# x times g ahead of the squares for the second tile, its first group in single chunks, and two buffers for the states

## The edit

For the second tile alone (t == 1, first normalisation) each of the two square operations now also names the four x times g chunks of its half among what it reads, so that it comes behind them. The first group of the second tile is issued as eight single matmuls that each wait for one chunk, as that of the first tile was. The matmul that sums the squares of the second tile (`N1[1].S`) stands two groups later in TensorE's order. The states of prompt (`p`) and sample (`s`) each have a place of their own in SBUF; before, both were gathered in the same 272 bytes. The new helper `square` has a branch for VectorE that is not used here.

```diff
@@ make_ctx
+        so_o = so_at[tag]
         c.so = vf32(so_o, 68).rearrange("p (c n) -> p c n", c=4); pg.place(("so", tag), so_o, 272)
-    so_o = ARENA_BYTES - 320
+    so_at = {"p": ARENA_BYTES - 320, "s": ARENA_BYTES - 640}
@@ Norm.pre
+            then = [("H", HA[t], k) for k in range(KD)] if t == 1 and self.full else None
...
-                pg.op("act", lambda e, h=h, base=base: e.activation(out=SQA[:, base:base + 4 * n].rearrange("p (k n) -> p k n", k=4),
-                                                                    in_=xv[:, 4 * h:4 * h + 4, :], func=AF.Square),
-                      c_act(4 * n), reads=[("x", t, 4 * h + i) for i in range(4)], writes=keys)
+                def square(e, h=h, base=base):
+                    out, src = SQA[:, base:base + 4 * n].rearrange("p (k n) -> p k n", k=4), xv[:, 4 * h:4 * h + 4, :]
+                    if e is nc.vector:
+                        return e.tensor_tensor(out=out, in0=src, in1=src, op=ALU.mult)
+                    return e.activation(out=out, in_=src, func=AF.Square)
+                pg.op("act", square, c_act(4 * n), reads=[("x", t, 4 * h + i) for i in range(4)] + (then[4 * h:4 * h + 4] if then else []), writes=keys)
@@ zhold
-            b = zmm(t, kind, c, split=(t == 0 and i == 0))
+            b = zmm(t, kind, c, split=(t < 2 and i == 0))
@@ order of the program
     held = zhold(1, 0, 2)
+    zrun(0, 10, 12)
     N1[1].S()
-    zrun(0, 10, 14)
+    zrun(0, 12, 14)
     zflush(1, held)
```

## The program it belongs to

```python
def _rms(x, g):
    return x * lax.rsqrt(jnp.mean(x * x, axis=-1, keepdims=True) + EPS) * g

h = _rms(x, g_mix)
z = h @ w_in                     # 2048 columns: b | c | v | u, 512 each
a, new_conv = conv_mix(b, c, v)  # b * causal conv of 3 taps over c * v
m, new_pool = pool_mix(u)        # trailing means of 2, 4, 8, 16 rows, minus u, times w_pool
x = x + concat(a, m) @ w_out
f = relu(_rms(x, g_mlp) @ w_up)
x = x + (f * f) @ w_down
x = x + (p @ w_ple) * sigmoid(_rms(x, g_ple) @ w_ple_gate)
y = _rms(x, g_final)
# returned too: the last 2 rows of c * v and the last 15 rows of u, for the prompt and for each sample sequence
```

## The kernel as it stood

| what | value |
|---|---|
| time, median of 3 runs | 757.51 us (756.08 to 758.86) |
| profiled execution: its own time | 758.38 us |
| profiled execution: span of the slowest core (core 1) | 756.8 us |
| spans of cores 0 to 7 | 752.1, 756.8, 751.8, 755.0, 751.9, 754.9, 752.5, 755.4 us |
| busy: TensorE, VectorE, ScalarE, GpSimd | 96%, 66%, 42%, 29% |
| chain that ended last: TensorE, transfers, other | 90%, 6%, 4% |

### Its profile

How to read it: one execution, slowest core, us unless ns; L and a number is a source line. 1 busy time by engine, 2 the same in 40 slices (tenths; PEclk the granted TensorE clock), 3 DMA queues, 4 the chain that set the end, 5 groups by cost and what they waited for, 6 DMA issues and landing times.

```text
span 756.8 us, 12655 instructions; the slowest of 8 cores (751.8 to 756.8 us)
## 1 busy us (share of the span) xinstructions
PE 727.7 (96%) x4022; PEld 400.4 (53%) x4022; DVE 502.1 (66%) x870; ACT 317.7 (42%) x536; POOL 222.5 (29%) x242
## 2 busy tenths in 40 slices
PE   4889999999899999999999999999999999999994
PEld 2345555555455555555555555555555555555552
DVE  3578677887465666566566576666766766677644
ACT  3446526443672112112212236734534634845364
POOL 3437342751020000000000020223823643361644
PEclk9999999999999999999999999999999999999998
DMA  9996000025429334443233333333574893387502
GB/s 168 212 182 220 22 1 2 1 38 98 93 36 165 72 56 70 79 76 58 56 56 58 56 60 73 72 77 56 136 134 77 139 215 63 56 171 154 147 1 91
DMA packets 13825, 68.04 MB, mean 90 GB/s; under 512 B 1728, under 2 KB 3904, under 8 KB 8512
## 3 DMA queue, kind: packets, MB, share of 16 engines
q0 software_dynamic: 8064, 49.96, 37.9%
q1 hardware_dynamic: 5696, 17.27, 6.6%
HBM read 108.59 MB, written 8.59 MB: 155 GB/s over the span
## 4 chain that ended last, share of the span: by engine, by line
PE 90%; DMA 6%; issue 1%; ACT 1%; DVE 1%; POOL 1%; POOLq 0%; SPq 0%; DVEq 0%; ACTq 0%
PE ps L811 29%; PE ps L799 29%; PE ps L686 13%; PE ps L773 7%; PE ps L828 7%; DMA arena<-xt 3%; PE ps L821 2%; PE ps L613 1%; DMA arena<-w_in 1%; DMA st_p<-arena 1%; PE ps L600 1%; PE ps L760 0%; ACT arena L514 0%; POOL arena L577 0%; POOL arena L644 0%
## 5 line engine op out<-in xcount | busy, mean ns | idle before, releaser
L767 DVE TENSOR_TENSOR arena<-arena,ps 128x416 f32<-128x416 f32 x360 | 210.0, 586 | 45.4 <-PE ps L773 11.2
L811 PE MATMUL ps<-arena 128*128 128x416 bf16 x1280 | 236.3, 339 | 0.0
L799 PE MATMUL ps<-arena 128*128 128x416 bf16 x1280 | 233.4, 341 | 2.0 <-DVE arena L802 2.0
L799 PEld LDWEIGHTS ps<-arena 128*128 128x128 bf16 x1280 | 125.6, 98 | 105.2 <-issue 7.7
L804 ACT ACTIVATE arena<-arena 128x416 bf16<-128x416 f32 x160 | 86.5, 547 | 223.4 <-DVE arena L802 223.0
L811 PEld LDWEIGHTS ps<-arena 128*128 128x128 bf16 x1280 | 125.2, 98 | 100.5 <-issue 1.2
L802 DVE SCALAR_TENSOR_TENSOR arena<-ps,arena 128x416 f32<-128x416 f32 x160 | 94.1, 590 | 104.8 <-PE ps L799 93.7
L686 PE MATMUL ps<-arena 128*128 128x416 bf16 (+1 forms) x640 | 125.4, 347 | 6.5 <-DMA arena<-w_in 3.8
L686 PEld LDWEIGHTS ps<-arena 128*128 128x128 bf16 x640 | 63.3, 99 | 62.0 <-issue 14.1
L561 POOL TENSOR_TENSOR arena<-arena 128x416 f32<-128x416 f32 (+1 forms) x47 | 67.0, 1434 | 92.4 <-DVE arena L561 58.9
L514 ACT ACTIVATE arena<-arena 128x416 bf16<-128x416 f32 (+1 forms) x120 | 71.1, 635 | 15.7 <-PE ps L811 5.7
(11 more groups left out here) (76 smaller groups left out, 445.4 us busy)
## 6 DMA issues: line engine op xcount, KB each, us to landing
arena<-w_up POOLq DMA_DIRECT2D x19, 1024.0 KB, 9.3
arena<-w_down POOLq DMA_DIRECT2D x19, 1024.0 KB, 8.9
yt<-arena SPq DMA_DIRECT2D x19, 416.0 KB, 5.8
arena<-xt SPq DMA_DIRECT2D x8, 832.0 KB, 8.3
arena<-w_in POOLq DMA_DIRECT2D x8, 512.0 KB, 19.8
arena<-w_out POOLq DMA_DIRECT2D x2, 1024.0 KB, 42.0
arena<-w_gate POOLq DMA_DIRECT2D x1, 2048.0 KB, 18.0
arena<-xt SPq DMA_DIRECT2D x4, 432.0 KB, 7.4
```

The costliest lines, as they stand in the source:

```text
L767: pg.op("dve", lambda e: e.tensor_tensor(out=xs(t, d), in0=xs(t, d), in1=PS[b][:, 0:TS[t]], op=ALU.add), c_dve(TS[t]), reads=[("ps", b), ( ...
L799: pg.op("pe", [lambda e, k=k: e.matmul(PS[b][:, 0:TS[t]], lhsT=UPB[j % 2][:, k, c * 128:(c + 1) * 128], rhs=hs(t, k), start=(k == 0), stop ...
L811: pg.op("pe", [lambda e, i=i, j=j, w=w, k=k: e.matmul(PS[b][:, 0:TS[t]], lhsT=DNB[j % 2][:, k, d * 128:(d + 1) * 128], rhs=FT[w % NFT][:, ...
```

## Expected

TensorE was taken to bound the kernel, its matmuls 90% of the chain of waits. Front part 2.5 us plus states 3.7 (core 1) or 1.35 (core 3): slowest core gains about 5.3, 757.5 becomes 752.3 us, 8 in 10 between 750.0 and 755.0.

## Measured

Run time stayed within half a per cent, down by 0.28%.

The kernel with the change took 755.50 us (median of 12 runs) against 756.97 us for the kernel before in the same series. The ratio is 0.9972, 95% interval 0.9959 to 0.9984, so about 2.1 us less (1.2 to 3.1). The sign of the forecast was right; the size, 5.2 us, was not, and 755.5 us lies above the range of 750.0 to 755.0 us.

What follows compares the result with a forecast made beforehand.

Steps and rivals of the forecast that it cites:

- The sign of the forecast: Whole kernel: the change was to make it faster, chance 0.87; same 0.09, slower 0.04.
- the front part: Second tile's first two groups up to the sum of squares: TensorE 2.5 us further at the sum's matmul.
- The states, forecast at 3.7 us on one core and 1.35 us on another: Second state copy's 6.60 us wait for the first store: gain 3.7 us on core 1, 1.35 us on core 3.
- TensorE is through the second tile's first two groups about 4 us earlier: Second tile's start: first group begins at 37.3 us chunk by chunk, both groups end near 40.3, 4.3 us earlier.
- At the matmul that sums the squares TensorE is two groups further, less some 0.3 us of delay: Second tile's sum: two groups (2.8 us) put ahead fill most of the gap, less 0.3 us: 2.5 us gained.
- GpSimd's last add of the squares: Second tile, before the sum: square ends 2.2 us later, add ends at 44.3 to 45 us instead of 43.86.
- a low clock behind the old waits: Matmuls behind the x times g and states waits: sixteen take 4.66 us on core 1, 2.97 on core 3.
- The strongest way to the other side: Second tile's sum 3 us later, VectorE's evictions piling up, only the shorter-stall states' gain left, minus that: about 756.5 us.

## Afterwards

### Why the forecast had the direction and missed the size

The main cause of the measured outcome: the two places for the states, put in alone, took 0.33% (0.21% to 0.45%) off the time, about 2.5 us, and the rest of the change, put in alone, made no difference that can be measured (ratio 0.9996, 0.9985 to 1.0006). The whole change measured 2.1 us. The direction came out right through the states alone; of the 2.5 us forecast for the front part nothing was left.

**The states, forecast at 3.7 us on one core and 1.35 us on another: right.** VectorE no longer waits for the first store (6.60 us before), TensorE's wait behind it is gone on every core, and 2.5 us lies between the two figures. The 3.7 us belonged to one core in one execution; the other cores of that execution waited 0.27 to 1.52 us with no low clock behind it.

**TensorE is through the second tile's first two groups about 4 us earlier: right.** With the change the first group runs as the chunks come, and on core 1 both groups are through at about 40.4 us (the two groups of the first tile that follow, 2.8 us, end at 43.27); before, they ended at 44.65 us (39.99 + 4.66).

**At the matmul that sums the squares TensorE is two groups further, less some 0.3 us of delay: this step failed.** The forecast let GpSimd's last add of the squares end at 44.3 to 45 us, 0.4 to 1.1 us later than before, though it had the square 2.2 us later; it gave no reason why the rest would not arrive. On core 1 the add ended at 46.01 us, 2.05 us later after the arrival of x than before (9.79 against 7.74 us). TensorE, through with the groups put ahead of the sum at 43.27 us, waited 2.88 us, and the sum began 1.57 us later after x than before (9.93 against 8.36 us), not 0.3. Two things made the difference. The square ends 2.66 us later after x arrives, not 2.2, since another operation of ScalarE (0.59 us) had also gone ahead of it. And almost all of that reached the last add: between the square and that add GpSimd's queue took 6.15 us before and 5.54 us now. Before, GpSimd had stood idle for 0.59 and 1.00 us between its adds, in front of small operations of the first tile that waited for VectorE. Had both waits gone, the add would by an estimate from these figures have been about 1.1 us later (2.66 − 1.59), the top of the forecast; only the first of them went.

**The clock behind the new wait was not counted.** The forecast did count a low clock behind the old waits, as a gain, but none behind a new one, although its own figures leave TensorE idle there: the two groups ahead of the sum would be through at 43.1 us (40.3 + 2.8), and the sum would begin at 44.8 us (44.48 + 0.3). From the start of the sum to the first pooling matmul (the first matmul behind the same work in both kernels) core 1 took 5.38 us (46.15 to 51.53), core 2 3.69 us (43.86 to 47.55): 1.7 us more, at a mean granted clock of 0.68 against 1.00. Five of the eight cores had it. On core 1 the sum's delay exceeded the forecast by 1.3 us (1.57 − 0.3) and the low clock cost 1.7 us: 3.0 us together, against 2.5 us forecast for this place. So the stretch from the arrival of x to the first pooling matmul came out at 15.31 us where it had been 14.90.

That this wait ate the gain is shown from both ends. With the sum's matmul two groups later still, so that TensorE has work while GpSimd adds, the same stretch fell to 10.5 to 10.9 us on all cores, the clock behind it was granted in full on all eight, and the kernel took 751.61 us, ratio 0.9918 (0.9906 to 0.9930) to the kernel before. With the squares forced in front of x times g again and all else of the change kept, the last add ended 7.3 us after the arrival of x, the sum waited on no core, and the kernel took 753.83 us, ratio 0.9936 (0.9924 to 0.9949), where the states alone gave 0.9967 (0.9955 to 0.9979). The order of the two operations on ScalarE, the core of the front part, was thus the part that took back what the single chunks and the later sum had gained.

The strongest way to the other side that the forecast named, a sum that comes 3 us later behind GpSimd with VectorE's evictions piling up behind it, happened in part: the sum came 1.57 us later on core 1, and what piled up was slow matmuls, not evictions. It left about the states' gain, not less than that.

What stays open: why the clock fell on five cores and not on the other three.

### What to carry to other kernels

When an operand is put in front of its statistics on the same engine, follow the statistics to their own consumer before adding up the gain: the wait that is removed comes back there unless as much other work is put ahead of it, and here two more groups ahead of the sum were worth about 4 us. Follow it through the in-order queues on the way, with everything that stands between its steps, and price a new wait of TensorE with the slow matmuls that may come behind it. A stall of a few microseconds on an engine with much idle time, like VectorE's behind a store from a shared buffer, can be the whole gain, and a second place of 272 bytes per partition takes it away.

### What the runs showed of the hardware

A VectorE operation with two inputs in SBUF, the difference that the pooling takes on 416 columns, took 2.33 us where it takes 0.59 us alone (L729 of the change, at 40.68 and at 28.83 us on core 1). It began 0.06 us after a GpSimd add of 1.94 us and ended 0.45 us after it, as if it had stood still until the add was through. The Trainium skill, page "SBUF — State Buffer", section "Who interferes with whom", says that a VectorE instruction with two SBUF inputs contends with a GpSimd instruction that reads SBUF; the trace agrees, with 1.74 us lost. In the kernel before, the same operation (L723 there) stood beside a shorter add, of 1.06 us, and took 1.40 us. The order of the starts decided who lost: on core 5 of the change VectorE began 0.01 us before the add and took 0.58 us, and the add took 2.38 us instead of 1.94.

Waits of the same length did not cost the same. In the profiled execution of the change core 6 waited 2.87 us for the sum and took 3.69 us from the sum's start to the first pooling matmul (46.65 to 50.34), core 1 waited 2.88 us and took 5.38 us, and core 4 waited only 2.27 us and took 5.38 us too. The granted clock of that stretch was 0.68 or 0.69 on five cores and 1.00 on three, so the mean cost of such a wait has to be taken over cores, while the metric takes the slowest.
